# A neighbour table built later, its mask in small pieces, the first norm's squares from rows, and another order in the second mixer

### What is the reference?

```python
def rms_norm(x, g):
    y = x * lax.rsqrt(jnp.mean(x * x, axis=-1, keepdims=True) + EPS)
    return y * g

def swiglu(h, w_gate, w_up, w_down):            # width 2816
    return (jax.nn.silu(h @ w_gate) * (h @ w_up)) @ w_down

for layer in range(2):                          # first block
    h = rms_norm(x, ffn1_norm[layer])
    x = x + 0.5 * swiglu(h, ...)                # FFN 0, then FFN 2
    h = rms_norm(x, mix_norm[layer])
    # layer 0: even_mixer (global and windowed attention)
    # layer 1: odd_mixer: neighbourhood attention, logits + rel_bias, masked
    x = x + mixer(h, ...)
    h = rms_norm(x, ffn2_norm[layer])
    x = x + 0.5 * swiglu(h, ...)                # FFN 1, then FFN 3
x = rms_norm(x, final_norm)
# second block: 16 meta tokens ahead of x; latent, differential and windowed
# attention ("second" mixer), then an FFN and a last norm
```

### What does the change do?

The neighbour table is built after the norm ahead of the second FFN, with x updated for the third time (about 300 us), and no longer right after the first constants. Its mask is added by 28 instructions of 128 x 128 elements in place of two of 128 x 1792. The first norm's squares are taken by ScalarE from the rows of x as loaded, with their sum in the same instruction, so that VectorE's additions, TensorE's column sums and the mean are left out for it. In the first tile of the first FFN the copy of the norm's row comes ahead of a weight split. In the second mixer, some splits, score copies and projections change places. The last store is issued by ScalarE.

```diff
@@ GpSimd
             def norm_rstd(j):
+                if j == 0:
+                    pool.wait_ge(row_squares, TT)
+                    chain(nc.gpsimd.tensor_scalar(mean_sq[:, c:c + TT], sq_sum[:, c:c + TT], 1.0 / D, EPS, ALU.mult, ALU.add))
+                    power(rstd[:, c:c + TT], mean_sq[:, c:c + TT]).then_inc(rstd_ready, 1)
+                    return
...
             def near_table():
-                pool.wait_ge(x_turned, 4)
-                pool.wait_ge(consts_loaded, 16 * N_CONSTS)
+                pool.wait_ge(x_updated, 4 * INDEX[2] + 4)
...
-                    mask = const_of("near")[:, None, :].broadcast_to([P, 4 * n_rows, GRID_W])
-                    nc.gpsimd.tensor_tensor(rows, rows, mask, ALU.add).then_inc(near_masked, 1)
-                    pool.wait_ge(near_masked, g + 1)
+                    mask = const_of("near")[:, None, :].broadcast_to([P, 2, GRID_W])
+                    for r in range(0, 4 * n_rows, 2):
+                        nc.gpsimd.tensor_tensor(rows[:, r:r + 2], rows[:, r:r + 2], mask, ALU.add).then_inc(near_masked, 1)
+                    pool.wait_ge(near_masked, 2 * n_rows * (g + 1))
...
                 if step == ("norm", 0):
                     load_constants()
                     axial_tables()
+                    query_tables()
+                    rows_rstd(meta_squares, 1, META, RSTD_COL[META_NORM], meta_rstd)
+                if step == ("norm", 2):
                     near_table()
-                    rows_rstd(meta_squares, 1, META, RSTD_COL[META_NORM], meta_rstd)
@@ ScalarE
             def norm(j):
                 if j == 0:
+                    c = RSTD_COL[0]
+                    for t in range(TT):
+                        act.wait_ge(x_loaded, 16 * TT)
+                        nc.scalar.activation(xn[:, t, :], x_rows[:, t, :], ACT.Square, accum_out=sq_sum[:, c + t:c + t + 1]).then_inc(row_squares, 1)
                     act.wait_ge(gain_ready, 1)
...
-                if j == 0:
-                    split_any(2)
-                    for b in range(4):
-                        nc.scalar.activation(x_sq[:, b, :], x_bank(b), ACT.Square).then_inc(squares, 1)
...
             def final_norm():
...
+                act.wait_ge(low_ready, 1)
+                act.dma_start(out[0, P:2 * P, 0:512], xn[:, 1, 0:512]).then_inc(low_stored, 16)
...
             def ffn(n0, tile0):
-                split_any(n0 + 5)
+                if n0:
+                    split_any(n0 + 5)
                 act.wait_ge(row_made, tile0 // FT + 1)
                 nc.scalar.activation(rstd_row, y[:, 0, 0:SEQ], ACT.Copy).then_inc(row_copied, 1)
                 tanh(tile0, 0)
+                if not n0:
+                    split_any(n0 + 5)
@@ ScalarE, second mixer, pair j
+                    if j == 4:
+                        split(15)
...
+                    if j == 6:
+                        for i in range(2):
+                            act.wait_ge(diff_turned, i + 1)
+                            nc.scalar.activation(out_pair("second", 3 + i)[:, 0:SEQ], y[:, diff_bank(i), 0:SEQ], ACT.Copy).then_inc(diff_hi, 1)
...
-                    if j < 4:
+                    if j < 3:
                         split(9 + 2 * j)
@@ VectorE
-                    add_squares(j)
+                    if j > 0:
+                        add_squares(j)
@@ VectorE, second mixer, pair j
+                        scores(SECOND_PAIRS[j + 1][0])
+                        if j in COPY_BETWEEN:            # (5, 8)
+                            copy_second_probs(j)
+                        scores(SECOND_PAIRS[j + 1][1])
+                    if j not in COPY_BETWEEN:
+                        copy_second_probs(j)
@@ TensorE
-                column_sums(j)
+                if j > 0:
+                    column_sums(j)
@@ TensorE, second mixer, pair j
-                    for step in {4: (0, 1, 2), 5: (6, 7, 8), 6: (10, 11, 12)}.get(j, ()):
+                    for step in {4: (0, 1, 2), 5: (6, 7), 6: (10, 11)}.get(j, ()):
                         latent(step)
...
                         second_scores(j + 1)
+                    for step in {5: (8,), 6: (12,)}.get(j, ()):
+                        latent(step)
                     second_turn(j)
```

More of the change, by code:

```diff
@@ L426, in build @@
         inner_squares, inner_added = sem("inner_squares"), sem("inner_added")
+        row_squares = sem("row_squares")
         sums_added, sums_made, mean_ready = sem("sums_added"), sem("sums_made"), sem("mean_ready")
-        last_squares, last_gained, low_ready, high_ready = sem("last_squares"), sem("last_gained"), sem("low_ready"), sem("high_ready")
+        last_squares, last_gained, low_ready, high_ready, low_stored = (
+            sem("last_squares"), sem("last_gained"), sem("low_ready"), sem("high_ready"), sem("low_stored"))
         rows_made, rows_copied, x_scaled = sem("rows_made"), sem("rows_copied"), sem("x_scaled")
@@ L484, in build @@
         BIASES = {"odd": (0, 16), "second": (16, N_BIAS)}
+        COPY_BETWEEN = (5, 8)
         META_PROB = {un.u: j % 2 for j, units in enumerate(SECOND_PAIRS) for un in units if not un.diff}
@@ L611, in _ @@
             sp.dma_start(out[0, P:2 * P, 512:1024], xn[:, 1, 512:1024]).then_inc(stored, 16)
-            sp.wait_ge(low_ready, 1)
-            sp.dma_start(out[0, P:2 * P, 0:512], xn[:, 1, 0:512]).then_inc(stored, 16)
-            sp.wait_ge(stored, 16 * 3)
+            sp.wait_ge(stored, 16 * 2)
+            sp.wait_ge(low_stored, 16)
         @block.gpsimd
@@ L644, in norm_rstd @@
                 i, c = INDEX[j], RSTD_COL[j]
+                if j == 0:
[3 more added lines that the diff above has]
+                    return
                 if j == 7:
                     sum_inner_squares()
-                pool.wait_ge(mean_ready, i + 1)
+                pool.wait_ge(mean_ready, i)
                 if j == 7:
@@ L783, in near_table, with query_tables @@
                     rows = near_rows.rearrange("p h r c -> p (h r) c")
-                    mask = const_of("near")[:, None, :].broadcast_to([P, 4 * n_rows, GRID_W])
-                    nc.gpsimd.tensor_tensor(rows, rows, mask, ALU.add).then_inc(near_masked, 1)
-                    pool.wait_ge(near_masked, g + 1)
+                    mask = const_of("near")[:, None, :].broadcast_to([P, 2, GRID_W])
+                    for r in range(0, 4 * n_rows, 2):
+                        nc.gpsimd.tensor_tensor(rows[:, r:r + 2], rows[:, r:r + 2], mask, ALU.add).then_inc(near_masked, 1)
+                    pool.wait_ge(near_masked, 2 * n_rows * (g + 1))
                     for i in range(2):
                         pool.dma_start(heads[i], halves_of[i]).then_inc(near_stored, 16)
-                pool.wait_ge(near_stored, 64)
+            def query_tables():
+                pool.wait_ge(x_turned, 4)
+                pool.wait_ge(row_squares, TT)
                 pool.dma_start(q_turned, a["const"][:, N_CONST:N_CONST + N_TURNED]).then_inc(q_table_loaded, 16)
@@ L1194, in second_mix @@
                         latent_copy(step)
[L1195 to L1198, removed]
                 for un in SECOND_PAIRS[-1]:
@@ L1318, in _ @@
                     if step[1] == 0:
-                        for n in range(3, AHEAD):
+                        for n in range(2, AHEAD):
                             split_any(n)
@@ L1413, in add_squares @@
                 i, acc = INDEX[j], sq_acc[:, 0, :]
-                dve.wait_ge(squares, 4 * i + 2)
+                dve.wait_ge(squares, 4 * i - 2)
                 chain(nc.vector.tensor_tensor(acc, x_sq[:, 0, :], x_sq[:, 1, :], ALU.add))
-                dve.wait_ge(squares, 4 * i + 3)
+                dve.wait_ge(squares, 4 * i - 1)
                 chain(nc.vector.tensor_tensor(acc, acc, x_sq[:, 2, :], ALU.add))
-                dve.wait_ge(squares, 4 * i + 4)
+                dve.wait_ge(squares, 4 * i)
                 chain(nc.vector.tensor_tensor(acc, acc, x_sq[:, 3, :], ALU.add))
@@ L1422, in mean_of @@
             def mean_of(j):
-                dve.wait_ge(sums_made, INDEX[j] + 1)
+                dve.wait_ge(sums_made, INDEX[j])
                 c = RSTD_COL[j]
@@ L1516, in ffn @@
                 add_half(tile0, 0, 1)
-                split_lo(n0 + 5, (n0 + 5) % RING)
+                if n0:
+                    split_lo(n0 + 5, (n0 + 5) % RING)
                 dve.wait_ge(row_copied, tile0 // FT + 1)
@@ L1704, in second_mix @@
                     if j + 1 < len(SECOND_PAIRS):
-                        for un in SECOND_PAIRS[j + 1]:
-                            scores(un)
-                    copy_second_probs(j)
+                        scores(SECOND_PAIRS[j + 1][0])
[4 more added lines that the diff above has]
+                        copy_second_probs(j)
+                    if j == 4:
+                        split(15)
+                    if j == 6:
+                        for i in range(2):
+                            diff_lo(i)
                     if j == 2:
@@ L1721, in second_mix @@
```

(7 more changed lines are left out.)

### What does the profiler show before the change?

One profiled execution on the slowest core, in us unless ns is written; L12 is line 12 of the kernel. 1 busy time (PEld: TensorE's weight loads), 2 busy tenths in 40 slices (PEclk: granted clock), 3 DMA queues, 4 the chain that ended last, 5 costly groups with the idle time before them and its releaser, 6 DMA issues.

```text
span 1302.6 us, 24400 instructions
## 1 busy us (share of the span) xinstructions
PE 1276.8 (98%) x8491; PEld 1139.2 (87%) x8491; DVE 996.7 (77%) x1864; ACT 733.9 (56%) x1327; POOL 128.8 (10%) x202
## 2 busy tenths in 40 slices
PE   7999999999999999999999999999999999999997
PEld 6989999789999998999989889999998968888886
DVE  6878778968877779777786769877776676877775
ACT  5545555766555556555565556555556554655553
POOL 3321002310000000000003202000005410000000
PEclk9999999999999999999999999999999999999999
DMA  9998655726766656666649537766657412666650
GB/s 262 267 248 267 188 186 149 174 78 197 211 185 186 192 162 197 191 192 187 185 144 260 178 102 233 214 186 192 190 156 175 141 46 81 198 191 189 183 175 33
DMA packets 295612, 233.57 MB, mean 179 GB/s; under 512 B 13180, under 2 KB 270532, under 8 KB 295552
## 3 DMA queue, kind: packets, MB, share of 16 engines
q1 hardware_dynamic: 288576, 214.07, 56.1%
q0 software_dynamic: 6688, 18.60, 5.8%
q10 hardware_dynamic: 288, 0.10, 0.0%
HBM read 229.79 MB, written 7.55 MB: 182 GB/s over the span
## 4 chain that ended last, share of the span: by engine, by line
PE 90%; DVE 4%; DMA 2%; ACT 2%; issue 1%; POOL 0%; POOLq 0%; ACTq 0%; DVEq 0%; SPq 0%
PE gu L2004 43%; PE y L2016 16%; PE y L2096 4%; PE gu L2385 4%; PE y L2058 3%; PE gu L2212 2%; PE y L2039 2%; PE gu L2181 2%; PE gu L2039 2%; DMA sb_w_raw<-in_ffn_w_gate 2%; PE gu L1971 1%; PE y L2423 1%; DVE sb_w_lo L1344 1%; PE gu L2400 1%; PE y L2412 1%
## 5 line engine op out<-in xcount | busy, mean ns | idle before, releaser
L2004 PE MATMUL gu<-sb_act_t,sb_w_hi 128*128 128x512 f32 x1680 | 589.2, 395 | 0.5 <-DVE sb_w_lo L1344 0.5
L1344 DVE TENSOR_TENSOR sb_w_lo<-sb_w_raw,sb_w_hi 128x1024 fp32r<-128x1024 f32 (+1 forms) x405 | 498.0, 1234 | 95.3 <-ACT sb_w_hi L900 89.3
L900 ACT ACTIVATE sb_w_hi<-sb_w_raw 128x1024 fp32r<-128x1024 f32 (+1 forms) x405 | 423.8, 1052 | 69.7 <-PE y L2016 30.9
L2004 PE MATMUL gu<-sb_act_t,sb_w_lo 128*128 128x256 f32 x1680 | 435.4, 280 | 0.0
L2004 PEld LDWEIGHTS gu<-sb_act_t,sb_w_hi 128*128 128x128 f32 x1680 | 308.1, 188 | 56.1 <-DVE sb_w_lo L1344 0.6
L2004 PEld LDWEIGHTS gu<-sb_act_t,sb_w_lo 128*128 128x128 f32 x1680 | 316.8, 189 | 14.9
L2016 PE MATMUL y<-sb_hid_t,sb_w_hi 128*128 128x256 f32 x1216 | 220.0, 281 | 3.1 <-DVE sb_hid_t L1498 3.1
L964 ACT ACTIVATE sb_work<-gu 128x256 f32<-128x256 f32 x220 | 83.7, 382 | 233.3 <-PE gu L2004 228.8
L2016 PEld LDWEIGHTS y<-sb_hid_t,sb_w_hi 128*128 128x128 f32 x1216 | 191.9, 189 | 6.8 <-DVE sb_w_lo L1344 3.4
L2016 PE MATMUL y<-sb_hid_t,sb_w_lo 128*128 128x256 f32 x608 | 170.9, 281 | 0.0
L1477 DVE TENSOR_TENSOR sb_work<-gu,sb_work 128x256 f32<-128x256 f32 x220 | 92.6, 423 | 95.9 <-ACT sb_work L964 95.8
(11 more groups left out here) (353 smaller groups left out, 1645.2 us busy)
## 6 DMA issues: line engine op xcount, KB each, us to landing
sb_w_raw<-in_ffn_w_gate SPq DMA_DIRECT2D x88, 512.0 KB, 3.9
sb_w_raw<-in_ffn_w_up SPq DMA_DIRECT2D x88, 512.0 KB, 3.9
sb_w_raw<-in_ffn_w_down SPq DMA_DIRECT2D x88, 512.0 KB, 3.8
sb_w_raw<-in_odd_w_qkv SPq DMA_DIRECT2D x24, 512.0 KB, 6.0
sb_w_raw<-in_w_gate SPq DMA_DIRECT2D x22, 512.0 KB, 3.9
sb_w_raw<-in_w_up SPq DMA_DIRECT2D x22, 512.0 KB, 3.9
sb_w_raw<-in_w_down SPq DMA_DIRECT2D x22, 512.0 KB, 3.6
sb_w_raw<-in_even_w_in SPq DMA_DIRECT2D x12, 512.0 KB, 3.8
```

The costliest lines, as they stand in the source:

```text
L900: nc.scalar.activation(w_hi[:, slot, 0:w], w_raw[:, slot, 0:w], ACT.Copy).then_inc(hi_done, 1)
L1344: nc.vector.tensor_tensor(w_lo[:, slot, 0:w], w_raw[:, slot, 0:w], w_hi[:, slot, 0:w].bitcast(F32), ALU.subtract).then_inc(lo_done, 1)
L2004: ins = nc.tensor.matmul(gu[:, b, w, 0:width], part[:, s, cols], act_t[:, k, 0:width], start=(k == 0 and i == 0), stop=(k == KT - 1 and i ...
```

### How long did it take before?

| | |
|---|---|
| median of three runs | 1301.82 us |
| the profiled execution's own time | 1304.67 us |
| its span | 1302.6 us |
| granted clock of TensorE, mean | 0.995 |
| TensorE (PE) busy | 1276.8 us, 98% |
| VectorE (DVE) busy | 996.7 us, 77% |
| ScalarE (ACT) busy | 733.9 us, 56% |
| GpSimd (POOL) busy | 128.8 us, 10% |
| TensorE's longest waits | 6.2 us for the gains at the start; 3.1 us for a hidden tile of VectorE at 78 to 81 us |
| DMA, 0 to 100 us | 0.9 to 1.1 of the 16 engines' time |
| DMA, 300 to 310 and 310 to 320 us | 0.25 and 75 GB/s; 0.76 and 227 GB/s |

### What did the forecast say?

TensorE was taken to bound the kernel, busy 1276.8 of 1302.6 us. Gains of 4.9 - 0.7 + 2.0 + 0.4 = 6.6 us took 1301.8 to 1295.2 us, range 1292.2 to 1299.0.

### What happened to the run time?

New time over old: 0.9975, so close to no change.

The kernel after took 1297.51 us (median of 20 runs, 1295.45 to 1303.70), the kernel before 1301.74 us (median of 20, 1297.98 to 1304.43). The ratio is 0.9975, with a 95% interval of 0.9964 to 0.9985: 3.3 us faster (2.0 to 4.7), where 6.6 were forecast. In the experiments each ratio is taken against runs of the kernel before that were made along with it.

What follows compares the result with a forecast made beforehand.

Steps and rivals of the forecast that it cites:

- The table: TensorE's gap at 75 to 85 us: building the neighbour table after 300 us removes about 4.9 us there, less 0.7 allowed.
- the early stall: At 75 to 85 us, beside the neighbour table's transfers and mask: 3.1 us of TensorE gap and 1.8 at lower clock.
- the weight ring starts full: After 300 us, with room in the DMA queues: no TensorE stall expected at the table's new place, 0.7 us allowed.
- The mask in pieces: After 300 us: short mask pieces give VectorE its turn between them; no TensorE stall expected, no separate size.
- The start: First norm, 16.28 to 18.87 us: additions of squares leave the chain; up to 2.3 us free, counted as 2.0.
- The second mixer: At 1050 to 1080 us, TensorE idle for 2.2 us: the new order should save 0.4 us.
- The last store: At the kernel's end: the store leaves by another queue, worth nothing.

### Why the prediction had the direction and not the sizes

The prediction had the way and a range that holds the time (1292.2 to 1299.0 us for 1297.51), but its gain was twice the measured one, and its largest and smallest gains were nearly exchanged. That the total came inside the range is in part luck: one term far too large and one far too small offset each other. The main cause of the measured gain is the second mixer's new order: put alone into the kernel before, it made it 3.9 us faster (1.8 to 5.9), and in the traces it shortens that stretch from 138.3 or 139.8 us to 136.5. Taken out of the full change it counted for less in the timed runs: what was left was still 2.1 us faster than before, against 3.3 for the whole. The neighbour table's move, forecast as the largest part, gave nothing that can be measured: alone it took 1301.71 us against 1302.23 (from 2.1 us faster to 1.4 slower).

- **The table, forecast at 4.9 us less 0.7.** That the table made the early stall was right: the kernels with the early table show it, and with the table later no such gap is left there. The step that failed is the next one, that after 300 us "the weight ring starts full" and the DMA queues have room, so that TensorE would not stall; 0.7 us were allowed. In the kernel after the DMA engines are full from 305 to 365 us (0.97 to 1.07 of their time), with 5.4 MB of table transfers beside the weights. In all four traces with the later table a weight load issued at 312 to 316 us took 14.6 to 16.8 us, and TensorE was idle for 1.3 to 2.2 us. A ring of six blocks, used at three blocks per 8.39 us (5.56 + 2.83 in the chain), gives 16.8 us from a load's issue to its use, an estimate from those two rows: a full ring covers no more than such a load. From the start of the second FFN to the third FFN's last rows those kernels take 2.0 to 2.8 us longer than the kernel before; that is what the 0.7 measured.
- **The early stall was read too large.** In the trace it cost 5 us (the first FFN's last rows begin at 197.98 us before, at 192.92 with the table later alone). But the profiled executions of the four kernels with the early table lay 1.7 to 2.7 us above the median of their timed runs (1304.67 against 1302.23 for before), those of the four with the later table within 0.5 us. An estimate from these: the stall costs an ordinary run about 2 to 3 us, as much as the new one. Whether the profiling itself lengthens it is open; the profiled execution's time stood beside the median and should have been taken off the term.
- **The mask in pieces.** That VectorE would get its turn between them was right: its splits took 1.35 to 1.48 us beside the pieces, where one took 4.17 beside the whole mask and 1.22 alone. The Trainium skill, GPSIMD Engine Reference, section Specifications, has GpSimd's SBUF interfaces shared with VectorE, with contention for VectorE's instructions with two SBUF inputs; the split reads two tiles in SBUF, and the traces agree (1.22 us alone, 4.17 beside the mask). After the move the mask bounded nothing: without any mask the kernel after had the same stall and took 1296.97 us, a ratio of 0.9963 to before against 0.9975, with intervals that overlap. At the early place it was otherwise. The long split stands in the chain of the early stall, and the 2.95 us by which it ran over 1.22 are nearly the whole gap of 3.1 (an estimate from these rows). So the pieces alone, with the table left early, might have won much of the stall with no new one after 300 us; that kernel was not tried.
- **The start, forecast at 2.0 us.** The mechanism, additions that leave the chain, held: the second tile began at 17.3 to 18.7 us, not 20.06. Alone it made the kernel 2.1 us slower, since it also starts the constants and the table sooner, and TensorE stood for 5.8 us beside the table instead of 3.1. With the table away it is a gain: table and start together are 2.1 us faster than before (0.3 to 3.9), the table alone 0.4, which leaves about 1.7 for the start, an estimate with an uncertainty wider than itself. Some of the gain can be lost again: in the trace of the kernel after TensorE waits 1.0 us at 24 us, and 1.9 us at 33 to 35 us behind a weight load of 11.47 us issued among the constants' loads; in the two other traces with the same start and the later table it has neither wait. What the start is worth depends on where the table is, which a sum of terms hid.
- **The second mixer, forecast at 0.4 us.** This term, the most mis-sized of the sum, measured 3.9 us alone, and 1.8 to 3.3 in the traces. The waits fell from 3.7 to 1.4 us, which alone is over five times the term; the prediction read one 30 us window with 2.2 us of idle TensorE and counted a fraction of it, with no look at each wait and the instruction moved for it. And one wait of 0.88 us, behind a weight split on ScalarE, was followed by a fall of the clock to 0.50 (1.2 GHz), worth another 1.5 us in the executions that have it (139.8 us for the stretch against 138.3). Putting just that split back lost 2.2 of the 3.9 us by ratio, with intervals that overlap, and the stretch took 138.4 us, again with the fall; against 139.8 that leaves 1.4 us for the other moves.
- **The last store.** Worth nothing was forecast, and it was not tried alone. From the FFN after the second mixer to the end both traces take the same (195.3 us before, 195.5 after), so nothing asks for more.

What stays open: the single parts do not sum exactly (3.9 and 2.1 us against 3.3 measured for all), but their intervals, some 4 us wide, cover that.

### What carries over to other kernels?

A block of transfers that collides with a weight stream can collide again wherever it is put while that stream runs, as the table did after 300 us; compare its length at full DMA load with the ring's lead before counting its move as a gain. When a change carries two remedies for one stall, here a later place and smaller pieces, try each alone. Add up TensorE's waits in a hand-ordered stage one by one, each with the instruction that held its releaser, and look at the clock in the microseconds behind each of them. When a profiled execution lies above the median, a stall that varies from run to run may be read too large in it.

### What was not expected of the hardware?

In the second mixer one wait of 0.88 us was followed, in three of five traces that have it, by a granted clock of 0.50 instead of 1.00, which came 0.3 to 1 us after TensorE's return and lasted for some 3 us; in the two others the clock stayed at 1.00, and with a wait of 0.55 us it stayed there in three of three. That the shorter wait is what keeps the clock up is argued from these eight traces and not shown: over the timed runs the mean granted clock is 0.9968 with the new order alone against 0.9964 before, but about 0.9973 for the kernel after both with the new order and without it. The Trainium skill, TensorE: Matmul & The Clock Gate, Part 1, has the two levels, 1.2 and 2.4 GHz, and lets activity set them; the 0.50 and 1.00 of these windows agree with the two levels.

The runs of one unchanged kernel spread over 7 us (1298.04 to 1305.09 in 35), and their times go with the mean granted clock: the seven runs at 0.995 have a median of 1304.91 us, the five at 0.997 one of 1299.78. Which stage lowers the clock in a long run is open, as those runs have no trace.
